# Turning part of x on GpSimd and VectorE instead of TensorE, in a three-layer fp32 transformer kernel

## What was changed

For turn n=1, 3 and 5 (behind the mixers) the first two quarters, and for n=2 and 4 (behind the MLPs of the first two layers) the first three quarters are no longer turned by TensorE. GpSimd moves 32x32 blocks between partition groups, 16 copies for a quarter in four steps (`w`), into `xshift`; one VectorE instruction then transposes each 32x32 block in place of its own partitions into `xturn`, and `gained` reads `xturn` in SBUF instead of a PSUM bank. GpSimd does this for the first two layers' mixers between the steps of its first `ssm_build`, for their MLPs ahead of `xgf`, and for the third layer ahead of `hidden`. ScalarE's squares of such a quarter come before its gains instead of after them.

```diff
+SHIFT_MLP, SHIFT_ATTN = 2, 3
+    region = [side_end, side_end + 2 * 4 * 4 * S]
+    xshift = place("xshift", [P, 4, S], where=region)
+    xturn = place("xturn", [P, 4, S], where=region)
...
+        def own_shifts(n):
+
+            return 0 if n == 0 else SHIFT_MLP if n % 2 else SHIFT_ATTN
...
             def turn_x(n, c):
                 for k in range(4 * c, 4 * c + 4):
-                    if c:
+                    if c > own_shifts(n):
                         pe.wait_ge(xlo_ready, KT * n + k - 3)
...
-                            pe.wait_ge(evac_done, evacuated(Tb + 4 * c - 1))
-                            turn_x(n, c - 1)
+                            if c - 1 >= own_shifts(n):
+                                pe.wait_ge(evac_done, evacuated(Tb + 4 * c - 1))
+                                turn_x(n, c - 1)
...
-                        if c and t == 0:
+                        if c and t == 0 and c - 1 >= SHIFT_MLP:
                             pe.wait_ge(evac_done, evacuated(T0 + T_O + 8 + 2 * c - 1))
                             turn_x(2 * l + 1, c - 1)
...
-            def gained(n, c, gain, g0):
+            def gained(n, c, gain, g0, shifts=0, first=0, turned=0):          # ScalarE
+                if c < shifts:
+                    act.wait_ge(xturn_ready, first + c + 1)
                 for k in range(4 * c, 4 * c + 4):
-                    act.wait_ge(xt_done, KT * n + k + 1)
-                    act.activation(xg_hi[:, k, META:], bank[4 + k % 4][:, 0:S], ACT.Copy, scale=par_at(gain, g0 + k)).then_inc(xhi_ready, 1)
+                    if c >= shifts:
+                        act.wait_ge(xt_done, turned + k - 4 * shifts + 1)
+                    act.activation(xg_hi[:, k, META:], xturn[:, k % 4, :] if c < shifts else bank[4 + k % 4][:, 0:S], ACT.Copy,
+                                   scale=par_at(gain, g0 + k)).then_inc(xhi_ready, 1)
...
                 def before_mlp(c):
-                    gained(2 * l + 1, c, "mlp_g", l * KT)
-                    squared(2 * l + 1, c)
+                    if c < SHIFT_MLP:
+                        act.wait_ge(evac_done, evacuated(T0 + T_O + 8 + 2 * c + 1))
+                        squared(2 * l + 1, c)
+                    gained(2 * l + 1, c, "mlp_g", l * KT, SHIFT_MLP, SHIFT_LAYER * l, TURNS_LAYER * l + KT)
+                    if c >= SHIFT_MLP:
+                        squared(2 * l + 1, c)
...
-            def gained(n, c, gain, g0):
+            def gained(n, c, gain, g0, shifts=0, first=0):                    # VectorE
+                if c < shifts:
+                    dve.wait_ge(xshift_ready, first + c + 1)
+                    dve.transpose(xturn[:].rearrange("p k n -> p (k n)"), xshift[:].rearrange("p k n -> p (k n)")).then_inc(xturn_ready, 1)
                 for k in range(4 * c, 4 * c + 4):
                     dve.wait_ge(xhi_ready, KT * n + k + 1)
-                    dve.scalar_tensor_tensor(out=xg_lo[:, k, META:], in0=bank[4 + k % 4][:, 0:S], scalar=par_at(gain, g0 + k),
-                                             in1=xg_hi[:, k, META:].bitcast(F32), op0=ALU.mult, op1=ALU.subtract).then_inc(xlo_ready, 1)
+                    dve.scalar_tensor_tensor(out=xg_lo[:, k, META:], in0=xturn[:, k % 4, :] if c < shifts else bank[4 + k % 4][:, 0:S],
+                                             scalar=par_at(gain, g0 + k), in1=xg_hi[:, k, META:].bitcast(F32),
+                                             op0=ALU.mult, op1=ALU.subtract).then_inc(xlo_ready, 1)
...
+            def shift(T, c, first):                                           # GpSimd
+                pool.wait_ge(evac_done, evacuated(T))
+                if first + c:
+                    pool.wait_ge(xturn_ready, first + c)
+                for w in range(4):
+                    if w:
+                        pool.wait_ge(xshift_moved, 3 * (first + c) + w)
+                    for a in range(4):
+                        own, to = 32 * a, 32 * (a ^ w)
+                        last = pool.tensor_copy(xshift[to:to + 32, :, :].rearrange("p k (m n) -> p m k n", m=2)[:, :, :, own:own + 32],
+                                                x[own:own + 32, :, W * c:W * c + W].rearrange("p m (k n) -> p m k n", n=P)[:, :, :, to:to + 32])
+                    last.then_inc(xshift_moved, 1) if w < 3 else last.then_inc(xshift_ready, 1)
+                pool.wait_ge(xshift_ready, first + c + 1)
...
-                ssm_build(FCH * l)
+                ssm_build(FCH * l, lambda c: shift(T0 + T_O + 8 + 2 * c + 1, c, SHIFT_LAYER * l))
...
                 for c in range(NC):
+                    if c < SHIFT_ATTN:
+                        shift(T0 + T_FFN + T_FFN_LAST + 4 * c + 3, c, SHIFT_LAYER * l + SHIFT_MLP)
                     for m in range(2):
...
+            for c in range(SHIFT_MLP):
+                shift(T_O2 + T2 + 2 * c + 1, c, SHIFT_LAYER * DEPTH)
             for f in range(FCH):
                 hidden(T_FFN2, H_B2, f)
```

## The computation

```python
def first_block(x, ...):
    for l in range(2):
        h = rms_norm(x, attn_norm[l])
        proj = h @ w_in[l]
        ...                                   # three mixers
        x = x + mixed @ w_o[l]
        h = rms_norm(x, mlp_norm[l])
        x = x + jnp.square(jax.nn.relu(h @ w_up[l])) @ w_down[l]
    return rms_norm(x, final_norm)

def second_block(x, ...):                     # one layer, 16 meta tokens ahead of x
    h = _rmsnorm(h_res, norm_mix_g[l])
    proj = h @ w_in[l]
    ...                                       # attention and a state space mixer
    h_res = h_res + mix @ w_out[l]
    h2 = _rmsnorm(h_res, norm_mlp_g[l])
    h_res = h_res + jnp.square(jax.nn.relu(h2 @ w_up[l])) @ w_down[l]
```

## Baseline

| what | value |
|---|---|
| time, median of 3 runs | 3114.48 us (3113.45 to 3115.21) |
| the profiled execution | 3119.11 us, span 3117.3 us |
| TensorE matmul, busy | 3097.5 us, 99% |
| VectorE, busy | 1838.0 us, 59% |
| ScalarE, busy | 1465.6 us, 47% |
| GpSimd, busy | 716.5 us, 23% |
| granted TensorE clock, mean | 0.998 |
| chain that ended last | PE 96%, DVE 2%, ACT 1%, issue 1% |

### One profiled run, no edit

One profiled execution on the slowest core, in us unless ns is written; L12 is line 12 of the kernel. 1 busy time (PEld: TensorE's weight loads), 2 busy tenths in 40 slices (PEclk: granted clock), 3 DMA queues, 4 the chain that ended last, 5 costly groups with the idle time before them and its releaser, 6 DMA issues.

```text
span 3117.3 us, 45296 instructions
## 1 busy us (share of the span) xinstructions
PE 3097.5 (99%) x16368; PEld 2657.7 (85%) x16368; DVE 1838.0 (59%) x2369; ACT 1465.6 (47%) x2274; POOL 716.5 (23%) x746
## 2 busy tenths in 40 slices
PE   8999999999999999999999999999999999999999
PEld 7888888888888888888888888889888888888887
DVE  5676655555555567675555555557686555555554
ACT  5454544444445545464443444552565434444443
POOL 1423241231411143042314151114030101001010
PEclk9999999999999999999999999999999999999999
DMA  6544565655656554455556555668433555555554
GB/s 241 189 152 156 187 220 189 219 189 188 219 189 218 192 186 153 163 181 210 195 186 219 187 216 189 225 211 277 175 117 143 189 198 189 195 192 188 189 189 162
DMA packets 68944, 598.04 MB, mean 192 GB/s; under 512 B 14320, under 2 KB 24816, under 8 KB 34496
## 3 DMA queue, kind: packets, MB, share of 16 engines
q1 hardware_dynamic: 57216, 588.17, 51.7%
q10 hardware_dynamic: 11184, 5.49, 0.7%
q0 software_dynamic: 400, 2.44, 0.2%
HBM read 577.93 MB, written 18.15 MB: 191 GB/s over the span
## 4 chain that ended last, share of the span: by engine, by line
PE 96%; DVE 2%; ACT 1%; issue 1%; DMA 0%; ACTq 0%; DVEq 0%
PE bank L676 94%; PE bank L788 1%; DVE w_lo L1728 1%; PE bank L947 0%; ACT w_hi L1214 0%; PE bank L836 0%; DMA par<-params 0%; DVE sb L2248 0%; DMA urow<-us 0%; DVE w_lo L1722 0%; DVE gbuf L2213 0%; DVE ks L2191 0%; ACT act_hi L1564 0%; DVE act_lo L2221 0%; ACT sqj L1239 0%
## 5 line engine op out<-in xcount | busy, mean ns | idle before, releaser
L676 PE MATMUL bank<-xg,w_hi 128*128 128x512 f32 (+1 forms) x4256 | 1432.7, 385 | 1.3 <-issue 1.2
L676 PE MATMUL bank<-xg,w_lo 128*128 128x256 f32 (+1 forms) x4064 | 1142.1, 281 | 0.0
L676 PEld LDWEIGHTS bank<-xg,w_hi 128*128 128x128 f32 x4256 | 788.7, 188 | 167.7 <-issue 1.9
L1722 DVE TENSOR_TENSOR w_lo<-raw,w_hi 128x1024 fp32r<-128x1024 f32 x512 | 668.4, 1342 | 439.5 <-ACT w_hi L1225 439.2
L1225 ACT ACTIVATE w_hi<-raw 128x1024 fp32r<-128x1024 f32 x512 | 514.0, 1052 | 634.4 <-PE bank L676 634.4
L676 PEld LDWEIGHTS bank<-xg,w_lo 128*128 128x128 f32 x4064 | 764.6, 188 | 0.9
L676 PE MATMUL bank<-w_hi,act_hi 128*128 128x512 f32 x1920 | 752.5, 392 | 0.2 <-issue 0.2
L676 PE MATMUL bank<-w_hi,act_lo 128*128 128x512 f32 x1920 | 747.7, 389 | 0.0
L676 PE MATMUL bank<-w_lo,act_hi 128*128 128x512 f32 x1920 | 747.2, 389 | 0.0
L1728 DVE TENSOR_TENSOR w_lo<-raw,w_hi 128x1024 fp32r<-128x1024 f32 x510 | 625.5, 1233 | 168.7 <-ACT w_hi L1214 168.1
L1214 ACT ACTIVATE w_hi<-raw 128x1024 fp32r<-128x1024 f32 x514 | 514.6, 1052 | 175.6 <-PE bank L676 148.6
(11 more groups left out here) (346 smaller groups left out, 2010.7 us busy)
## 6 DMA issues: line engine op xcount, KB each, us to landing
raw<-stream SPq DMA_DIRECT2D x260, 2048.0 KB, 7.7
stabs<-ssm_tabs SPq DMA_DIRECT2D x8, 1176.0 KB, 9.7
rdo<-stabs SPq DMA_DIRECT2D x8, 768.0 KB, 9.4
ssm_bc<-smat SPq DMA_DIRECT2D x8, 640.0 KB, 11.7
raw<-stream SPq DMA_DIRECT2D x4, 1024.0 KB, 8.3
stabs<-ssm_f SPq DMA_DIRECT2D x8, 512.0 KB, 10.8
drv<-stabs SPq DMA_DIRECT2D x8, 512.0 KB, 6.2
trig<-stabs SPq DMA_DIRECT2D x8, 408.0 KB, 6.9
```

The lines of the kernel that those rows point to most:

```text
L676: return pe.matmul(o, a, b, start=start, stop=stop, skip_group_check=True)
L1722: dve.tensor_tensor(flat_lo[j][:, 1024 * h:1024 * h + 1024], flat_raw[r][:, 2048 * j + 1024 * h:2048 * j + 1024 * h + 1024], flat_hi[j][:, ...
```

## Timing with the edit

Slower: a run takes 1.6% more time than it did.

The changed kernel takes 3167.09 us (median of 4 runs, 3163.78 to 3167.52) against 3114.85 us before: ratio 1.0164, 95% interval 1.015 to 1.0178. It is 52 us slower. Its profiled execution took 3167.52 us, with a span of 3165.7 us.

The account below looks back on a forecast made before the run. The prediction took TensorE as the bound where the change acts: 3114.5 us, minus 10.6 for 12 removed turns of 0.88 us, plus 3.6 of stalls, gives 3107.5 us, range 3102.5 to 3115.5.

Parts of the forecast that it names:

- The sum: Whole kernel: 3114.5 us less 10.6 for 12 removed turns plus 3.6 of stalls gives 3107.5 us.
- What bounds the kernel, and the price of a turn: Where the change acts, TensorE bounds, busy 99% of the span; a quarter's turn costs 0.88 us, 12 cost 10.6.
- The copies' time and what hides it: A quarter's 16 GpSimd copies take about 8 us; at the MLP's ends, copies up to some 8 us stay hidden.
- The order behind the copies: VectorE runs split, wait, transpose of about 1.2 us, gains, addition, next split; three MLP turns stall 1 to 1.5 us.
- No stall at the layers' ends: At the layers' ends, no stalls were expected, since a quarter lasts four tiles there.
- The strongest way to the other side: VectorE holds copies to 11 us a quarter; splits 4 to 6 us late twice per MLP turn; about 3122 us; slower 0.23.

## Looking back

### Why the prediction was wrong

The main cause: ScalarE and VectorE, which work through their instructions in order, were made to wait for GpSimd's 16 block copies of a quarter (8.8 to 10.7 us), and for what stands behind those waits, the parts of the next weights and the addition to x, TensorE waited 39.7 us in all. The sum had 3.6 us of such stalls. With all copies still made but nobody waiting for them, neither VectorE's transpose nor ScalarE's squares of products that GpSimd makes behind the copies, the kernel took 3106.82 us, 6.2 us less than the kernel before on the same chip; as changed it took 3167.09, 52 us more than before.

**What bounds the kernel, and the price of a turn: held.** The prediction had TensorE as the bound and 0.88 us for a quarter's eight transposes. Where the waits were taken away, most of that appeared: with only the layers' ends changed and their gains one tile later, the two stretches with three removed turns each (2.6 us) became 2.7 and 1.7 us shorter.

**The copies' time and what hides it: this step failed first.** The prediction gave about 8 us to a quarter's 16 copies and said that copies up to some 8 us stay hidden. The price came from two different products of GpSimd (1.95 and 1.28 us), in rows that do not show what ran beside them. The copies took 8.8 to 10.7 us, and in the mixers of layers 1 and 2 the second quarter had less than 8 us to hide them in: between the addition to x and the transpose VectorE had only 5.2 us of subtractions. With eight copies instead of 16 that quarter's copies took 7.0 us, and VectorE still waited 2.1 us. A copy takes 0.39 us when nothing disturbs it, with 0.05 us between two, so 16 take 7 us alone. Beside a split of weights it takes longer. Single instructions of the changed kernel, from narrow windows of the timeline:

```profile
293.53 1.22 DVE L1755 TENSOR_TENSOR w_lo<-raw,w_hi 128x1024 fp32r<-128x1024 f32 x1
294.08 0.92 POOL L2576 COPY xshift<-x 32x256 f32<-32x256 f32 x1
294.66 1.42 DVE L1755 TENSOR_TENSOR w_lo<-raw,w_hi 128x1024 fp32r<-128x1024 f32 x1
295.04 1.30 POOL L2576 COPY xshift<-x 32x256 f32<-32x256 f32 x1
297.28 0.39 POOL L2576 COPY xshift<-x 32x256 f32<-32x256 f32 x1
298.86 1.23 DVE L1755 TENSOR_TENSOR w_lo<-raw,w_hi 128x1024 fp32r<-128x1024 f32 x1 [2.78 <-ACT w_hi L1241]
299.05 1.29 POOL L2576 COPY xshift<-x 32x256 f32<-32x256 f32 x1
```

Each subtraction of two SBUF operands shown here holds one copy until it is over: the copy of 299.05 ends at 300.34, the subtraction of 298.86 at 300.09. Between subtractions the copies take 0.39 us again. Four held copies in a quarter add (598 - 396 ns) x 16 = 3.2 us, mean against median. The Trainium skill, page "SBUF — State Buffer", section "Who interferes with whom", states that a VectorE instruction with two SBUF inputs contends with a GpSimd instruction that reads SBUF, that the contention is an exclusive lock, and that the order of issue decides who blocks. The trace agrees: 0.92 to 1.30 us instead of 0.39 for the copies that began during a subtraction, and 0.39 for the one in between.

**The order behind the copies: failed.** I had VectorE reach its wait when the copies were nearly done, and then a transpose of 1.2 us and gains of 1.65 us. The transpose measured 1.25 us, but 0.8 us pass between it and the first gain (ScalarE's high part comes in between). VectorE stood idle 47.5 us in 12 waits for the copies. The four gains took 2.68 us for the first quarter of the first layer's mixer and 5.70 us for the second, where GpSimd, done with its copies, went on with its table products. Single instructions, from narrow windows (one gain of the first quarter, two of the second):

```profile
306.69 1.32 POOL L2497 TENSOR_TENSOR ssm_f<-ssm_bc,ssm_cpow 128x640 f32<-128x640 f32 x1
306.81 1.49 DVE L1771 SCALAR_TENSOR_TENSOR xg<-xturn,par,xg 128x256 fp32r<-128x256 f32 x1
...
322.38 1.57 POOL L2500 TENSOR_TENSOR ssm_f<-ssm_f,ssm_tabs 128x640 f32<-128x640 f32 x1
323.02 1.21 DVE L1771 SCALAR_TENSOR_TENSOR xg<-xturn,par,xg 128x256 fp32r<-128x256 f32 x1 [0.79 <-ACT xg L1251]
...
326.83 1.60 POOL L2503 TENSOR_TENSOR ssm_f<-ssm_f,ssm_tabs 128x640 f32<-128x640 f32 x1
326.96 1.76 DVE L1771 SCALAR_TENSOR_TENSOR xg<-xturn,par,xg 128x256 fp32r<-128x256 f32 x1
```

Each of these gains ended 0.3 us after the product that ran when it began; the three others of the first quarter, with no product running when they began, took 0.47 to 0.48 us. In addition TensorE's remaining turn waits for the addition that stands behind all this: 5.7 us in each of the first two layers' mixers, which the sum had no term for. In all TensorE waited 8.6, 8.6 and 6.0 us behind the three mixers, where the prediction had 1 to 1.5.

**No stall at the layers' ends: failed.** The prediction held those free because four tiles go by for each quarter. They lost 7.8 and 10.6 us, and TensorE waited 16.5 us in the two. The time was there, but the instructions stood in the wrong place: with only these quarters changed the kernel took 3129.83 us, and with the very same work put one tile later on ScalarE and VectorE 3108.37 us (3117.47 before on that chip). A second wait was not seen at all: ScalarE squares products that GpSimd now makes behind the copies. In the changed kernel it lies hidden behind the wait for the transpose and comes out once that is gone. With the copies put into a tile that nobody reads, but still ahead of those products, each of these stretches stayed 9 us longer than before; with the products ahead of the copies they came out 2.0 and 1.5 us shorter.

**The clock: a term that was missing.** In the first layer's mixer the granted clock was 1.00 until TensorE began to wait; after a window of 6 us in which it worked 0.30 us the next showed 0.50, which is 1.2 GHz. Over the execution its mean was 0.993 instead of 0.998, an estimated 16 us. A microsecond of waiting so cost some 0.4 us more on average (16 of 39.7, an estimate).

**The strongest way to the other side** was the right mechanism, copies held by VectorE to 11 us and weights late, and its price of 3122 us was far too low: it counted the six quarters behind the mixers alone and no clock. Its own terms, six times 4 to 6 us, would give 3128 to 3140 us if all of it reached TensorE.

What stays open is the share of the slowed gains in the first two mixers. With eight copies instead of 16 VectorE's wait for the second quarter of the first fell from 5.6 to 2.1 us, the gains stayed at 5.71 us, and a loss of 5 us was left in each of the two mixers. Against the 1.65 us of the kernel before, these gains hold the addition to x up by 4 us, so by an estimate up to 8 of TensorE's 39.7 us of waits can be theirs. The kernels in which nobody waits do not separate this, since their gains no longer ran beside the table products.

### What to carry to other kernels

Before work is moved from the busiest engine to an idle one, look at who has to wait for it: an engine that works in order and also feeds the busiest engine passes on any wait, however idle it is on average (VectorE was busy 59% here). Put the consumer of the slow engine's result as late in its queue as the data allow; here one tile later turned 12 us of loss into 9 of gain. When one wait is taken away, look for a second one that it hid. Time a helper engine by the stretch where it will run, with the instructions that will run beside it.

### What was not expected of the hardware

- A GpSimd copy of 32 partitions x 256 took 0.39 us, and one that began during a VectorE subtraction of two SBUF operands 0.92 to 1.30 us: it lasted until 0.25 us after that instruction was over.
- It also works the other way: a VectorE gain of two SBUF operands took 1.21 to 1.76 us beside GpSimd's table products and 0.47 to 0.48 us with none beside it. With one operand in PSUM, in the kernel before, it took 0.47 to 0.48 us, also beside such products.
- Behind waits of TensorE of 2.9 and 5.7 us in the first layer's mixer the granted clock was 0.72 and 0.50 in the next windows of 6 us.
